# Sparse attention in pairs of heads on the two halves of the array, with bias addition and minimum in one VectorE instruction per segment

**Profile.** One profiled execution on the slowest core, in us unless ns is written; L12 is line 12 of the kernel. 1 busy time (PEld: TensorE's weight loads), 2 busy tenths in 40 slices (PEclk: granted clock), 3 DMA queues, 4 the chain that ended last, 5 costly groups with the idle time before them and its releaser, 6 DMA issues.

```text
span 3041.9 us, 49637 instructions
## 1 busy us (share of the span) xinstructions
PE 2947.5 (97%) x16944; PEld 2562.0 (84%) x16944; DVE 2118.6 (70%) x3202; ACT 1371.4 (45%) x1786; POOL 172.4 (6%) x81
## 2 busy tenths in 40 slices
PE   7998999999999999969999999999999999999998
PEld 5877788888888888958878888888888888888887
DVE  4974777885887687557776777777756766675674
ACT  4324555653454455324444455454345543343444
POOL 4864000000000000000000000000000000000000
PEclk9998899999999999889999999999999999999998
DMA  9655135655555565435445655555555655656553
GB/s 229 177 139 120 58 91 166 192 183 190 184 187 188 187 190 166 128 99 143 141 142 182 178 172 165 172 172 174 187 164 175 196 191 184 196 178 201 181 181 123
DMA packets 596729, 507.34 MB, mean 167 GB/s; under 512 B 90123, under 2 KB 594715, under 8 KB 596251
## 3 DMA queue, kind: packets, MB, share of 16 engines
q1 hardware_dynamic: 595040, 503.61, 54.9%
q0 software_dynamic: 560, 2.12, 0.2%
q10 hardware_dynamic: 1035, 0.40, 0.1%
HBM read 503.88 MB, written 2.12 MB: 166 GB/s over the span
## 4 chain that ended last, share of the span: by engine, by line
PE 91%; DVE 6%; issue 1%; ACT 1%; DMA 0%; DVEq 0%; SPq 0%; ACTq 0%
PE banks L1518 55%; PE banks L1519 28%; PE banks L1573 2%; PE banks L1505 1%; DVE arena L865 1%; DVE w_lo L849 1%; DVE banks L1043 1%; PE banks L1592 1%; PE banks L1712 0%; PE banks L1832 0%; DMA cst<-tables 0%; PE banks L1879 0%; PE banks L1738 0%; PE banks L1835 0%; PE banks L1600 0%
## 5 line engine op out<-in xcount | busy, mean ns | idle before, releaser
L1518 PE MATMUL banks<-hp,w_hi 128*128 128x512 f32 x4416 | 1573.8, 400 | 24.3 <-issue 10.0
L531 ACT ACTIVATE w_hi<-w_raw 128x1024 fp32r<-128x1024 f32 (+2 forms) x960 | 996.9, 1045 | 1212.2 <-PE banks L1519 1206.1
L849 DVE TENSOR_TENSOR w_lo<-w_raw,w_hi 128x1024 fp32r<-128x1024 f32 (+2 forms) x889 | 1062.0, 1205 | 565.7 <-ACT w_hi L531 548.6
L1519 PE MATMUL banks<-hp,w_lo 128*128 128x256 f32 x4416 | 1241.9, 281 | 0.0
L1518 PEld LDWEIGHTS banks<-hp,w_hi 128*128 128x128 f32 x4416 | 835.8, 189 | 226.5 <-issue 18.5
L1518 PE MATMUL banks<-yp,w_hi 128*128 128x512 f32 x2880 | 1014.8, 397 | 2.7 <-DVE yp L1267 2.6
L1519 PEld LDWEIGHTS banks<-hp,w_lo 128*128 128x128 f32 x4416 | 840.8, 190 | 2.4 <-issue 1.9
L1519 PE MATMUL banks<-yp,w_lo 128*128 128x256 f32 x2880 | 808.3, 281 | 0.0
L1518 PEld LDWEIGHTS banks<-yp,w_hi 128*128 128x128 f32 x2880 | 543.3, 189 | 128.8 <-DVE yp L1267 3.6
L1519 PEld LDWEIGHTS banks<-yp,w_lo 128*128 128x128 f32 x2880 | 547.1, 190 | 0.1
L865 DVE TENSOR_REDUCE arena<-banks 128x256 f32<-128x512 f32 (+1 forms) x392 | 251.3, 683 | 120.1 <-PE banks L1519 119.8
(11 more groups left out here) (234 smaller groups left out, 1489.9 us busy)
## 6 DMA issues: line engine op xcount, KB each, us to landing
w_raw<-in_w_in SPq DMA_DIRECT2D x480, 256.0 KB, 3.0
w_raw<-in_w_up SPq DMA_DIRECT2D x352, 256.0 KB, 2.9
w_raw<-in_w_ffn_up SPq DMA_DIRECT2D x176, 256.0 KB, 3.7
w_raw<-in_w_ffn_gate SPq DMA_DIRECT2D x176, 256.0 KB, 3.0
w_raw<-in_w_down SPq DMA_DIRECT2D x160, 256.0 KB, 3.0
w_raw<-in_w_ffn_down SPq DMA_DIRECT2D x160, 256.0 KB, 3.0
w_raw<-in_w_out SPq DMA_DIRECT2D x128, 256.0 KB, 3.2
w_raw<-in_w_mla_proj SPq DMA_DIRECT2D x64, 256.0 KB, 3.0
```

The lines of the kernel that those rows point to most:

```text
L531: nc.scalar.activation(w_hi[:, s, 0:n], w_raw[:, s, 0:n], ACT.Copy).then_inc(hi_ready, 1)
L849: v.tensor_tensor(w_lo[:, s, 0:n], w_raw[:, s, 0:n], w_hi[:, s, 0:n].bitcast(f32), ALU.subtract)\
L1518: mm(banks[:, b, :], w_hi[:, s, at:at + P], rhs[:, kt, :], start=kt == kt_first, stop=False)
L1519: ins = mm(banks[:, b, 0:T], w_lo[:, s, at:at + P], rhs[:, kt, 0:T], start=False, stop=kt == kt_last)
```

**Starting point.**

| | before |
|---|---|
| median of 3 runs | 3037.05 us (3034.68 to 3042.62) |
| profiled execution: time, span | 3043.87 us, 3041.9 us |
| busy share of the span: PE, DVE, ACT | 97%, 70%, 45% |
| granted TensorE clock, mean of the span | 0.975 |
| 360 to 380 us: PE, DVE, ACT busy | 20.00, 15.28, 11.02 us of 20; granted clock 1.00 |
| 295 to 305 us: PE, DVE busy | 0, 9.97 us of 10; granted clock 0.50 |
| 315 to 320 us: PE busy | 5.00 us of 5; granted clock 0.50 |
| 325 to 330 us | granted clock 1.00 |
| row maxima of one head, DVE: 2x256, 2x128, 15, 7 columns | 0.69, 0.41, 0.16, 0.15 us |
| conv work on DVE, 285.6 to 293.6 us | reciprocal 1.74, three small steps 1.26, product 2.29, scale and offset 2.67 us |
| later conv work on DVE, from 298.2 and from 304.9 us | 2.28 and 2.28 us |

**Computes.**

```python
# 16 heads of 64, 4 key/value heads, 3 branches: compressed (15 keys), selected, window
s_cmp = einsum(q * 64**-0.5, k_cmp) + bias_c;  o_cmp = masked_softmax(s_cmp) @ v_cmp
s_sel = einsum(q * 64**-0.5, k_sel) + bias_s;  o_sel = masked_softmax(s_sel) @ v_sel
s_win = einsum(q * 64**-0.5, k_win) + bias_w;  o_win = masked_softmax(s_win) @ v_win
attn = g0 * o_cmp + g1 * o_sel + g2 * o_win          # sigmoid gates
conv = silu(layer_norm(depthwise_conv31(a * sigmoid(gate))))
x = x + concatenate([attn, conv]) @ w_out
```

**Patch.** Two heads (one pair) are now one step. In `scores` and `values` the matmuls of the two heads alternate; head a uses rows a*64 to a*64+63 of the array in `scores`, and columns a*64 to a*64+63 in `values`. The bias table is multiplied by 8, and VectorE forms -(scores + table)/8 and its minimum over each of the six segments in one `tensor_tensor_reduce`, in place of four additions and four `tensor_reduce`; the exponential is taken with scale -1. A conv unit adds its three products (256 columns each, `folded`) in one half of a bank, and VectorE adds one half in place of two. The conv branch's sum of squares, normalisation, gate and split move ahead, between groups 1 and 2 of the q projection, and TensorE begins the loop only with them done. All 16 conv units run inside the loop.

```diff
             nc.scalar.activation(conv_sq, conv_y, ACT.Square).then_inc(sem("conv_squares"), 1)
-            his("q", 0, 8, 16)
+            his("q", 0, 8, 12)
             root(ROOT["conv"], nv_conv)
-            his("w_out_conv", 0, 0, 2)
+            his("q", 0, 12, 14)
             act.wait_ge(sem("conv_affine"), 1)
             nc.scalar.activation(conv_sq, conv_y, ACT.Sigmoid).then_inc(sem("conv_sigmoid"), 1)
-            his("w_out_conv", 0, 2, 4)
+            his("q", 0, 14, 16)
+            act.wait_ge(sem("conv_gated"), 1)
+            nc.scalar.activation(yp[:, CT:KT, 0:T], conv_y, ACT.Copy).then_inc(sem("conv_hi"), 1)
+            his("w_out_conv", 0, 0, 4)
...
             def exps(h):
 
...
                 for j, (lo, hi_) in enumerate(NSA_SEG):
-                    ins = nc.scalar.activation(e[:, lo:hi_], e[:, lo:hi_], ACT.Exp, bias=m[:, j:j + 1], accum_out=l[:, j:j + 1])
+                    ins = nc.scalar.activation(e[:, lo:hi_], e[:, lo:hi_], ACT.Exp, bias=m[:, j:j + 1], scale=-1.0,
+                                               accum_out=l[:, j:j + 1])
...
+            def next_hi(n):
+                if n < 12:
+                    hi("w_out_conv", 0, n + 4)
+                else:
+                    hi("w_out", 0, n - 12)
+            exps(0)
+            exps(1)
+            for n in range(NQ // 2):
+                turned(2 * n)
+                next_hi(2 * n)
+                if n:
+                    y_hi(n - 1)
+                turned(2 * n + 1)
+                if n < NQ // 2 - 1:
+                    exps(2 * n + 2)
+                    exps(2 * n + 3)
+                next_hi(2 * n + 1)
             y_hi(NQ // 2 - 1)
-            his("w_out", 0, 2, 4)
             closing("w_out")
             tiny_root(ROOT[1], tiny(0), tiny(1))
...
-                v.tensor_copy(biasT[:, 2 * k:2 * k + 2, :], banks[:, 4 + k % 2, :].rearrange("p (a n) -> p a n", a=2))\
+                v.tensor_scalar(biasT[:, 2 * k:2 * k + 2, :], banks[:, 4 + k % 2, :].rearrange("p (a n) -> p a n", a=2),
+                                HD ** 0.5, None, ALU.mult)\
                     .then_inc(sem("bias_ready"), 1)
 
...
                 if g == 1:
...
                     dve.wait_ge(sem("conv_sum"), 2)
                     v.tensor_scalar(nv_conv[:, 0, :], banks[:, 7, T:], 1.0 / CCH, EPS, ALU.mult, ALU.add).then_inc(sem("variance"), 1)
...
+                    refine(ROOT["conv"], nv_conv)
+                    link(v.tensor_tensor(conv_y, conv_y, bcast(nv_conv[:, 2, :], CT), ALU.mult))
+                    for t in range(CT):
+                        ins = v.tensor_scalar(conv_y[:, t, :], conv_y[:, t, :], vcol("conv_ln_g", t), vcol("conv_ln_b", t),
+                                              ALU.mult, ALU.add)
+                    ins.then_inc(sem("conv_affine"), 1)
+                if g == 2:
+                    dve.wait_ge(sem("conv_sigmoid"), 1)
+                    v.tensor_tensor(conv_y, conv_y, conv_sq, ALU.mult).then_inc(sem("conv_gated"), 1)
+                    dve.wait_ge(sem("conv_hi"), 1)
+                    v.tensor_tensor(yp[:, CT:KT, T:], conv_y, yp[:, CT:KT, 0:T].bitcast(f32), ALU.subtract).then_inc(sem("mixed"), 1)
 
             def scores(h):
 
                 e, m = S[h % 3], m_nsa[h % 3]
                 late, early = banks[:, 2 + 2 * (h % 3), :], banks[:, 3 + 2 * (h % 3), :]
                 bt = biasT[:, h // 2 // GRP * 2 * GRP + h % 2 * GRP + h // 2 % GRP, :]
-                two = lambda ap: ap.rearrange("p (a n) -> p a n", a=2)
+                b1, c0 = bt[:, P:T], P + CLEN - 1
                 dve.wait_ge(sem("nsa_scores"), h + 1)
-                for dst, src, b in ((two(e[:, 0:512]), two(late), bcast(bt, 2)),
...
+                for j, src, b in ((4, late[:, 0:T], bt), (5, late[:, T:], bt), (1, early[:, 0:P], b1), (2, early[:, P:T], b1),
+                                  (3, early[:, 256:256 + NCMP], bt[:, CLEN - 1::CSTR]),
+                                  (0, early[:, 272:272 + NCMP0], bt[:, c0:c0 + CSTR * (NCMP0 - 1) + 1:CSTR])):
+                    lo_, hi_ = NSA_SEG[j]
+                    ins = v.tensor_tensor_reduce(e[:, lo_:hi_], src, b, -HD ** -0.5, 3e38, ALU.add, ALU.min, m[:, j:j + 1])
+                ins.then_inc(sem("nsa_max"), 1)
 
             def weighted(h):
...
             def conv_out(n):
                 used("w_out_conv", 0, n + 1)
-                b = CONV_BANK.get(n, 0)
-                link(v.tensor_tensor(x[:, n, :], banks[:, b, 0:T], x[:, n, :], ALU.add))
-                v.tensor_tensor(x[:, n, :], banks[:, b, T:], x[:, n, :], ALU.add).then_inc(chunk_out, 1)
+                v.tensor_tensor(x[:, n, :], banks[:, 0, n % 2 * T:(n % 2 + 1) * T], x[:, n, :], ALU.add).then_inc(chunk_out, 1)
...
+            scores(0)
+            scores(1)
+            lows("w_out_conv", 0, 0, 4)
+            weighted(0)
+            weighted(1)
+            for n in range(NQ // 2):
+                conv_out(2 * n)
+                if n < NQ // 2 - 1:
+                    scores(2 * n + 2)
+                    scores(2 * n + 3)
+                if n:
+                    y_lo(n - 1)
+                next_lo(2 * n)
+                if n < NQ // 2 - 1:
+                    weighted(2 * n + 2)
+                conv_out(2 * n + 1)
+                next_lo(2 * n + 1)
+                if n < NQ // 2 - 1:
+                    weighted(2 * n + 3)
+            y_lo(NQ // 2 - 1)
 
             def residual(c0):
                 def run(i):
...
+            def folded(ph, j, k0, ku, o, rhs, kt_last):
+
+                s, r = slot_of(ph, j)
+                pe.wait_ge(lo_ready[s], r + 2)
+                for k in range(ku):
+                    kt, wh, wl = k0 + k, w_hi[:, s, k * P:(k + 1) * P], w_lo[:, s, k * P:(k + 1) * P]
+                    mm(o, wh, rhs[:, kt, 0:T], start=k == 0, stop=False)
+                    mm(o, wh, rhs[:, kt, T:], start=False, stop=False)
+                    ins = mm(o, wl, rhs[:, kt, 0:T], start=False, stop=kt == kt_last)
+                ins.then_inc(unit_used, 1)
...
                     pe.wait_ge(sem("conv_done"), 1)
                     sums(banks[:, 7, 0:T], conv_y, CT).then_inc(sem("conv_sum"), 1)
-                if g == 2:
+                if g == 1:
                     pe.wait_ge(sem("conv_squares"), 1)
                     sums(banks[:, 7, T:], conv_sq, CT).then_inc(sem("conv_sum"), 1)
 
...
+            def scores(n):
+                pr = n // GRP
+                if n:
+                    pe.wait_ge(sem("nsa_pt"), 2 * n - 1)
+                heads = [(slice(a * HD, (a + 1) * HD), 2 + 2 * ((2 * n + a) % 3)) for a in range(2)]
                 for br in range(2):
+                    for r, b in heads:
+                        mm(banks[:, b, br * T:(br + 1) * T], qT[r, n, P:T], kvT[r, 1 + br, 0, pr, :], start=True, stop=True)
+                    for r, b in heads:
+                        mm(banks[:, b + 1, br * P:(br + 1) * P], qT[r, n, 0:P], kvT[r, 1 + br, 0, pr, 0:P], start=True, stop=True)
+                kc = kcm[:, pr * NCMP:(pr + 1) * NCMP]
+                for r, b in heads:
+                    mm(banks[:, b + 1, 256:256 + NCMP], qT[r, n, P:T], kc[r], start=True, stop=True)
+                for r, b in heads:
+                    mm(banks[:, b + 1, 272:272 + NCMP0], qT[r, n, 0:P], kc[r, 0:NCMP0], start=True, stop=True).then_inc(sem("nsa_scores"), 1)
 
             def turns(h):
...
+            def values(n):
+                pr = n // GRP
+                pe.wait_ge(sem("nsa_pt"), 2 * n + 2)
+                if n:
                     pe.wait_ge(sem("nsa_lo"), n)
+                for j in range(6):
+                    for a in range(2):
+                        r = slice(a * HD, (a + 1) * HD)
+                        o, pa, pb = banks[r, 1, 0:T], ptA[a], ptB[a]
+                        dst, vt, pt = ((o, vtm[:, 0, 0, pr, r], pa[:, 0:T]), (o, vtm[:, 1, 0, pr, r], pa[:, T:2 * T]),
+                                       (o[:, P:T], vtm[:, 0, 1, pr, r], pb[:, 0:P]), (o[:, P:T], vtm[:, 1, 1, pr, r], pb[:, P:T]),
+                                       (o[:, 0:P], vcm[0:NCMP0, pr, r], pb[0:NCMP0, 256:384]),
+                                       (o[:, P:T], vcm[0:NCMP, pr, r], pb[0:NCMP, 384:512]))[j]
+                        ins = mm(dst, vt, pt, start=j == 0, stop=j == 5, skip_group_check=True)
+                ins.then_inc(sem("nsa_pv"), 1)
 
             def conv_unit(n):
...
-                unit("w_out_conv", 0, n, CT, 8, P, (CONV_BANK.get(n, 0),), yp, KT - 1, (sem("mixed"), 1), CT)
+                free("w_out_conv", 0, n)
+                folded("w_out_conv", n, CT, 8, banks[:, 0, n % 2 * T:(n % 2 + 1) * T], yp, KT - 1)
 
             free("q", 0, 8)
             pe.wait_ge(sem("v_tok"), 2)
...
             scores(0)
+            pe.wait_ge(sem("mixed"), 1)
+            for n in range(NQ // 2):
+                turns(2 * n)
+                conv_unit(2 * n)
+                if n < NQ // 2 - 1:
+                    scores(n + 1)
```

(35 more changed lines are left out.)

**After the run.** Change in run time: -1.0%.

| | before | changed |
|---|---|---|
| median of the runs | 3036.51 us (3034.68 to 3042.62, 4 runs) | 3008.54 us (3005.02 to 3010.88, 4 runs) |
| profiled execution: time, span | 3043.87, 3041.9 us | 3005.02, 3003.2 us |
| busy: PE, DVE, ACT | 2947.5, 2118.6, 1371.4 us | 2911.6, 2100.2, 1370.0 us |
| first transposes (start) | 308.85 us | 300.85 us |
| two heads in the loop | 15.34 us | 12.11 us |

The ratio is 0.9900, with a 95% interval of 0.9884 to 0.9917: 28 us faster, where 21 us were forecast. The two profiled spans differ by 38.7 us. The profiled execution of before (3043.87 us) was longer than each of the four timed ones, and that of the changed kernel was the shortest of its four, so the spans show where time went, and the medians say how much.

The account below looks back on a forecast made before the run. The prediction took TensorE to bound the loop and VectorE to be the limit ahead of it; 13 us from the loop plus 9 before it, less 1 at its end, gave 21 us, so 3016 us, range 3005 to 3029.

Parts of the forecast that it names:

- TensorE bounds the loop: Loop of heads: TensorE is busy without a gap, one head taking 7.67 us.
- The size of the overlap: Scores and values in the loop: halves of the array overlap, a pair's scores 2.6 us instead of 3.7, values 2.7 instead of 4.0.
- the ratio of 0.6: Line 1835, two heads alternating between halves: four matmuls take 0.64 us, where four over all 128 rows take 1.06.
- The pair's period: Loop: 13.6 us a pair, TensorE needing about 13.2 instead of 15.3; 1.7 saved seven to eight times, 13 us.
- At the end of the loop: After the last pairs of heads: the end of the loop gives back 1 us.
- The fused bias and minimum: VectorE in the loop: a fused segment takes what an addition takes, 0.41 us for 256 columns.
- VectorE's load: Loop: VectorE sheds the maxima, 1.4 us a head, and half an addition, and needs 5.3 us a head.
- The forecast's way to be slower: Loop: fused instruction takes twice an addition, VectorE sets a period of 17 us a pair, time 3043 us; chance of slower 0.04.
- The conv unit: Conv units in the loop: three matmuls in place of two cost a unit some 0.1 to 0.2 us.
- The conv branch under the q projection: Before the loop: some 12 us of VectorE's conv work move under the q projection, first transposes 9 us earlier.
- The half clock stays: Ahead of and into the loop: TensorE works at half clock until about 324 us, and the change leaves that.

**Why the prediction was right, and where its terms were off.**

The kernel became 28 us faster (3036.5 to 3008.5 us, ratio 0.9900 with an interval of 0.9884 to 0.9917), against a forecast of 3016 us in 3005 to 3029. The main cause is that matmuls on different halves of TensorE's array run at the same time when their order alternates between the halves. With the matmuls of the two heads put one head after the other, and all else left as changed, the values of a pair went from 2.06 to 4.04 us, its scores from 1.86 to 3.26, the pair's period from 12.11 to 15.09 us, and the time to 3023.9 us (ratio 0.9949). That is half of the gain by the times, and 3.0 of the 3.2 us by which the change shortened a pair by the traces. The medians of four or five runs, each spread over 6 to 8 us, leave the share loose; the durations of the matmuls do not. The rest of the gain closes roughly: with the alternation and the fused bias and minimum both undone 0.0035 of the gain of 0.0100 was left (ratio 0.9965), and the conv branch moved ahead alone in the kernel before gave 0.0026.

Point by point:

- TensorE bounds the loop: right. Before, it was busy for all of a head's 7.67 us. In the changed kernel it works 11.74 of a pair's 12.11 us.
- The size of the overlap: this is the step that was mis-sized. The forecast took the ratio of 0.6 that the other attention stage showed, and kept it higher because short matmuls were held to be bound by weight loads: 2.6 us for a pair's scores and 2.7 for its values. They took 1.86 and 2.06, what one head had cost. The short matmuls overlapped as fully as the long ones: the four with 15 and the four with 7 columns took 0.13 and 0.22 us, as two and two of one head had before. The Trainium skill bears on it: in TensorEngine Tiling (Array Packing), Key Properties, different tiles can execute weight loads and matmuls in parallel, and its Overview puts the gain at up to 2 times. The traces agree, with 3.70 to 1.86 us for the scores and 4.04 to 2.06 for the values.
- The pair's period: 13.6 us were forecast, 12.11 came, so the loop gave 3.2 us seven times, 23 us in the trace, and not 13. The forecast had the chain through VectorE and ScalarE as long as TensorE's other work, and that was so: TensorE waits 0.35 us a pair for VectorE's weighting. At the end of the loop 1 us was to be lost, and TensorE waits 1.2 us there.
- The fused bias and minimum: forecast at an addition's 0.41 us for 256 columns, and right: 0.42 against 0.41 us. VectorE's load was set too high, at 5.3 us a head where 4.6 came (9.22 in a pair). The forecast's way to be slower, an instruction at twice an addition and a period of 17 us, does not follow from that load either: a second addition's time for each of the six segments is some 1.3 to 1.7 us a head, which with 5.3 gives 13 to 14 us of VectorE a pair. The fused form frees VectorE in time for the pairs. With separate additions and maxima the period was 13.61 us and the time 3016.8 us (ratio 0.9931), since TensorE then waited for VectorE. With separate additions and maxima and the heads one after the other as well, the period was 15.09 us, the same as with the overlap alone undone. So in the loop the fusion has no worth of its own; it keeps the overlap's gain from being lost in a wait.
- The conv unit: 0.1 to 0.2 us dearer were forecast; it went from 2.78 to 2.87 us. No run undid it alone, so what it is worth in the kernel's time is not shown.
- The conv branch under the q projection: 9 us were forecast for the first transposes, 8.0 came. The move took 12 us off VectorE there, but the q projection ended 4.3 us later, which the forecast did not have: TensorE stood still for 2.84 us, waiting for GpSimd's low part, which had waited for ScalarE, and ScalarE for VectorE's normalisation; then it had the half clock from about 281.3 to 284.8 us. VectorE's moved work and GpSimd's slowed each other there: one product took 4.41 us in place of 2.29, one unit of GpSimd's 3.96 in place of 2.40. With ScalarE's last two units of the q projection put ahead of its wait for the conv branch, the eight scalings of the normalisation took 8.84 us in place of 4.63, and the first transposes came no sooner (301.44 against 300.85 us). Moved alone in the kernel before, the conv branch gave a ratio of 0.9974, 8 us.
- "The half clock stays": wrong in the traces. After the first transposes it lasted 15.7 us before, 4.4 us in the changed kernel, and 6.4 us with only the conv branch moved. A head's eight transposes took 1.97 us at half clock and 1.09 at full, so the 11 us are worth about 5. In all seven traces of kernels with the conv branch moved the half clock lasted 2.9 to 6.4 us, and the 15.7 us stand in one trace, the only one of the kernel before. That points to the move; what in it brings the clock back sooner was not tested and stays open.

The misses lie the same way: the loop gave 10 us more than forecast in the trace, and the clock 5 us that the forecast put at nothing. The terms of the trace (23, 8 and 5, less 1 at the end of the loop) come to 35 us, above the 28 us of the medians. The profiled execution of the kernel before was longer than each of its four timed ones, and the stretch behind the stage alone varied from 2597 to 2607 us between the profiled executions of these kernels. So two terms were too small, and the time still lay in the range of 24 us, near its lower end.

**What to carry to other kernels.**

Where a matmul uses 64 rows or 64 columns of the array, look at the order of the matmuls and not at their number: alternating between the halves made a pair cost what one head had cost (1.86 and 2.06 us), and the same matmuls head by head gave back 3.0 of the 3.2 us that a pair had gained. Before counting such a gain, follow the chain through the other engines for the new, shorter period, as it then sets what must be shortened with it. Work moved under another phase is free only if the engines there do not slow one another: here 12 us of VectorE's work moved, and the first transposes came 8 us earlier.

**What the runs showed of the hardware.**

- Two halves overlapped by all of their time, in float32 and for short matmuls too: 24 matmuls of the values in 2.06 us, 86 ns each, where 12 of one head took 2.02 us, 168 ns each. Even head by head, the end of one half ran beside the start of the other (3.26 us for the scores in place of 3.70).
- VectorE and GpSimd slow each other down when both work from SBUF. One product of 2048 columns took 2.29 us with GpSimd idle and 4.41 us beside it, and GpSimd's unit went from 2.40 to 3.96 us. The Trainium skill, SBUF — State Buffer, section SBUF: two separate sides, calls the pair of ports that they share an exclusive lock, held for a whole instruction, and names for it VectorE instructions with two SBUF inputs and those in a 2-port mode. The product, which has two SBUF inputs, agrees, with 2.1 us of waiting, close to a GpSimd instruction of 2.4 us. The eight scalings, with one tensor input, were slowed as well, from 2.67 to 4.63 us beside one unit and to 8.84 us beside three; whether they ran in a 2-port mode no run here shows.
- A fused addition and minimum over 256 columns was recorded with 421 ns, the addition alone with 414. A head's six fused segments take VectorE 1.30 us with the reads of the accumulator (83 ns each), where four additions took 1.17 us and four additions with four maxima 2.3 us.
